# A hybrid encoder layer: bias tables under weight units, an earlier first fetch, a second norm split among output products, head norm in two parts

## The diff under test

The bias tables move into the buffers of the weight halves of units 24 and 25 (free in that stage), and are made behind the turns of units 21 and 22, with no common wait after the projection. The last unit's third group goes behind the turn of unit 22's rows. The halves of output units 24 to 26 are made during the attention over the caches. The first two weight units are fetched between the second and third modulation piece. Of the eight head norm chunks of groups 1 and 2, four are done after the first group's sums. The second norm of six tiles reads rows in place, its turns go one unit earlier, and its halves are written during group 2 over columns that are no longer read, which needs another layout of the feed-forward buffers.

```diff
-        PHASES = ["ssd", "proj_qkv", "attn_prompt", "attn_sample", "ffn"]
+        PHASES = ["ssd", "attn_prompt", "attn_sample", "ffn"]
...
-    BH = at("bias_hi", [P, NH, 256], tmpa_off, F32R)
-    BL = at("bias_lo", [P, NH, 256], xr_off + 4096, F32R)
+    BH = WH[0][:, :].rearrange("p (h n) -> p h n", h=NH)
+    BL = WL[0][:, :].rearrange("p (h n) -> p h n", h=NH)
...
-    FH = r("h2_hi", [P, KT, NA], F32R)
-    FL = r("h2_lo", [P, KT, NA], F32R)
-    GT = r("g_T", [P, FT, NA])
+    FH = [at("h2_hi", [P, KT, T], R2, F32R)]
+    FL = [at("h2_lo", [P, KT, T], R1, F32R)]
...
-        OUT_NORM_AT = [2, 3, 4, 5, 6, 7]
+        OUT_NORM_AT = [1, 2, 3, 4, 5, 6]
+        def up_bank(i):
+            return (i + 6) % 8
...
-            for c in range(4):
-                ada_in(c)
+            ada_in(0)
+            ada_in(1)
+            unit_in(0)
+            unit_in(1)
+            ada_in(2)
+            ada_in(3)
...
-            for n in range(12, 24):
+            for n in range(12, 23):
                 in_unit(n)
...
-                else:
+                elif n < 23:
                     kv_turn(n - 17)
+                if n == 21:
+                    bias_turns()
+                if n == 22:
+                    bias_s_turn()
+            in_group(23, 0)
+            in_group(23, 1)
+            kv_turn(6)
+            in_group(23, 2)
             kv_turn(7)
-            phase_end(pe, "proj_qkv")
-            pe.wait_ge(sem("bias_in"), 16 * (2 + 2 * NH))
-            for h in range(NH):
-                pe.matmul(PS[:, 6 + h // 2, (h % 2) * 256:(h % 2 + 1) * 256], C("flip"),
-                          BREV3[:, h, :] if h < 3 else BREV1[:, :], start=True, stop=True)
...
-            o_group(NH, NC)
+            o_group(NH, 2 * NH)
...
                 gate_and_add(mix_done, [GMS if 3 * g + jj == NPT else GMP for jj in range(3)], XM[g], XT_, "mix_out", "x_new")
+                if g == 0:
+                    o_group(2 * NH, NC)
...
             def x2_stats(jj):
-                ac.wait_ge(sem(f"xr_in{jj % 2}"), dma_count[f"xr_in{jj % 2}"])
-                if jj >= 2:
-                    ac.wait_ge(sem("h_turned"), 2 * (jj - 1))
-                ch(ac.activation(N2[:, jj % 2, :], XR[:, jj % 2, :], ACT.Square, accum_out=STAT[:, 48 + jj:49 + jj]))
+                ac.wait_ge(sem("x_new"), 2 * (jj + 1))
+                ch(ac.activation(N2J[:, :], X2_ROWS[jj], ACT.Square, accum_out=STAT[:, 48 + jj:49 + jj]))
...
             for n in range(12, 24):
-                w_hi(n + 2)
+                if n + 2 < N_OUT0:
+                    w_hi(n + 2)
...
+                if b < 3:
+                    w_hi(N_OUT0 + b)
                 if b >= 1:
                     attn_out(b - 1)
...
+                    if g == 2 and f >= 2:
+                        h2_split(f - 2)
...
-            ac.wait_ge(sem("out_used"), 3 * KT)
-            for jj in range(6):
-                h2_split(jj)
...
             phase_end(gp, "attn_prompt")
+            for n in range(N_OUT0, N_OUT0 + 3):
+                w_lo(n)
             phase_end(gp, "attn_sample")
...
+                    if g == 2 and f >= 2:
+                        norm_tile(0, f - 2, N2R[0], FH[0], FL[0])
-            for jj in range(6):
-                norm_tile(0, jj, N2R[0], FH[0], FL[0])
             w_lo(N_FFN0 + 2)
```

More of the change, by code:

```diff
@@ L225, in build @@
     BREV3 = at("bias_flipped_a", [P, 3, 256], brev_off)
+    BIASS = at("bias_sample", [P, 144], brev_off)
+    IDR = at("ident_r", [P, P], brev_off + 576, F32R)
     BREV1 = at("bias_flipped_b", [P, 256], xr_off + 4608)
@@ L257, in build @@
     RST = r("o_rstd", [P, NG * NH, TG])
-    ORAW = at("o_normed", [P, 4, TG], R1 + KT * T * 4 + 4096)
+    ORAW = at("o_normed", [P, 4, TG], R2 - 4 * TG * 4)
     r = Region(R1 + KT * T * 4, R2)
     X0C = r("x_new_first", [P, D])
-    r.off += 8192
+    XT_ = r("x_tmp", [P, 2, 512])
+    GMP = r("gate_prompt", [P, D])
     XA = r("x_new", [P, 3, D])
     GMS = r("gate_sample", [P, D])
-    XT_ = r("x_tmp", [P, 2, 512])
-    GMP = r("gate_prompt", [P, D])
     XM = [[XR[:, 0, :], XR[:, 1, :], X0C[:, :]]] + [[XA[:, jj, :] for jj in range(3)]] * 2
@@ L269, in build @@
     FROW = at("ffn_conv_rows", [20, 2 * DFF], R4)
-    r = Region(KEEP_END, top)
     NA = 768
-    FH = r("h2_hi", [P, KT, NA], F32R)
-    FL = r("h2_lo", [P, KT, NA], F32R)
-    GT = r("g_T", [P, FT, NA])
+    HALVES_NA = NA // TG
+    FH = [at("h2_hi", [P, KT, T], R2, F32R)]
+    FL = [at("h2_lo", [P, KT, T], R1, F32R)]
+    beside_hi = at("beside_h2_hi", [P, KT, T], R2)
+    beside_lo = at("beside_h2_lo", [P, KT, T], R1)
+    GT = [at(f"g_T{f}", [P, HALVES_NA, TG], R1 + KT * T * 4 + f * NA * 4)[:, :, :] for f in range(12)] + \
+         [at(f"g_T{f}", [P, HALVES_NA, TG], R3 + (f - 12) * NA * 4)[:, :, :] for f in range(12, 18)] + \
+         [beside_lo[:, 2 * i:2 * i + 2, NA:T] for i in range(4)]
@@ L276, in build @@
+    CV = [[beside_hi[:, 2 * i:2 * i + 2, NA:T] for i in range(2)]]
+    CG = [beside_hi[:, 4:6, NA:T]]
+    CGS = [beside_hi[:, 6:8, NA:T]]
+    r = Region(R4, top)
     FFNC = r("ffn_conv_cols", [P, 2 * FT, 20])
     FTAIL = r("ffn_conv_tails", [P, 2 * FT, 2 + 2 * NB])
-    gh_off = r.off
+    ff = r.off
+    NU2 = 2 + 256 + NB * (TS + 2)
+    UV = [at("up_val", [P, 2, NA + 2], ff), r("up_val_b", [P, 2, NU2])]
+    UG = [at("up_gate", [P, 2, NA + 2], ff + (2 * (NA + 2) * 4 + 31) // 32 * 32), r("up_gate_b", [P, 2, NU2])]
@@ L279, in build @@
+    val_b = r("val_b", [P, 2, TG])
+    CV.append([val_b[:, i, :] for i in range(2)])
+    CG.append(r("gate_b", [P, TG])[:, :])
+    CGS.append(r("gate_silu_b", [P, TG])[:, :])
+    assert r.off >= ff + 4 * (NA + 2) * 4 + 32
+    SQJ = at("squares_unread", [P, D], r.off)
     GH = [r(f"g_hi{i}", [P, TG], F32R) for i in range(2)]
     GL = [r(f"g_lo{i}", [P, TG], F32R) for i in range(2)]
[L281 to L284, removed]
@@ L301, in build @@
-    N2R = [[at(f"h2_raw{i}", [P, KT, P], off)
-            for i, off in enumerate((R4, R4 + 4096, r.off, r.off + 4096, R3, gh_off))]]
-    r = Region(KEEP_END, KEEP_END + 2 * KT * NA * 4)
+    YSQR = XR[:, 0, :]
+    N2 = at("x2_normed", [P, 2, D], ff)
+    N2J = at("x2_squares_unread", [P, D], R2 - 6144)
+    N2R = [[at(f"h2_raw{i}", [P, KT, P], R3 + 4096 * i if i < 4 else ff + 8192 + 4096 * (i - 4)) for i in range(6)]]
+    X2_ROWS = XM[0] + XM[1]
+    r = Region(R2, R3)
     FNW = r("final_norm_rows", [P, D])
@@ L305, in build @@
     FGS = r("gate_ffn_sample", [P, D])
[L306 to L310, removed]
     FG = r("gate_ffn", [P, D])
     YT_ = r("y_tmp2", [P, 2, 512])
-    FROWS = at("ffn_tail_rows", [18, 2 * DFF], h2b)
+    h2_raw_b = r("h2_raw_b", [P, 2, KT, P])
+    tail_b = at("ffn_tail_rows_b", [18, 3, 512], R2 + 16384)
+    YA = r("y_new", [P, 3, D])
@@ L315, in build @@
+    N2R.append([h2_raw_b[:, jj % 2, :, :] for jj in range(3)])
+    FH.append(at("h2_hi_b", [P, KT, T], R1, F32R)[:, :, 0:TG])
+    FL.append(at("h2_lo_b", [P, KT, T], R1, F32R)[:, :, TG:2 * TG])
+    tail_a = at("ffn_tail_rows_a", [18, KT, T], R1)
+    FROWS = [tail_a[:, q, 0:512] for q in range(8)] + [tail_b[:, q, :] for q in range(3)]
     ctx = ExitStack()
@@ L340, in build @@
         ONCE = {
-            "pe_once": ["cond_turned", "setup_turned", "dt_raw", "dt_turned", "tails_turned", "sums", "state_turned", "yo_rows", "bias_turned", "ffn_turned"],
-            "dve_once": ["cond_T", "bias_vec", "dt_by_heads", "dt_n", "dta", "sums_out", "tail_rows", "state_rows", "bias_ready", "q_blocks"],
+            "pe_once": ["cond_turned", "setup_turned", "dt_raw", "dt_turned", "tails_turned", "sums", "state_turned", "yo_rows", "bias_turned", "bias_s_turned", "ffn_turned"],
+            "dve_once": ["cond_T", "bias_vec", "dt_by_heads", "dt_n", "dta", "sums_out", "tail_rows", "state_rows", "bias_ready", "bias_s", "q_blocks"],
             "act_once": ["cond_silu", "dt_ln", "decays", "ssy_sd"],
@@ L475, in build @@
         NC = NG * NH
-        O_SUMS_BEFORE = {0: range(0, 4), 1: range(4, 6), 3: range(6, 8), 4: range(8, 10), 5: range(10, 12)}
+        O_SUMS_BEFORE = {0: range(0, 4), 1: range(4, 6), 2: range(6, 8), 3: range(8, 10), 4: range(10, 12)}
         LATE_FETCH, LATE_STATS = 2 * FT - 8, [2 * FT - 5, 2 * FT - 4]
@@ L517, in _, with unit_in @@
                 setup(LQK[:, i, :], a[n].to_broadcast([P, DK]))
-            for c in range(4):
-                ada_in(c)
+            def unit_in(n):
+                sp.dma_start(WR[:, n % 3, :].rearrange("p (k n) -> p k n", k=KT) if len(units[n].shape) == 3
+                             else WR[:, n % 3, :], units[n]).then_inc(sem(f"w_raw{n % 3}"), 16)
+            ada_in(0)
[4 more added lines that the diff above has]
+            ada_in(3)
             def pair_in(i):
@@ L529, in pair_in @@
                       .then_inc(sem(f"pair_in{i % 2}"), 16)
-            for n in range(NU):
+            for n in range(2, NU):
                 if n == 3:
@@ L541, in _ @@
                     weights_ready(sp, n - 3)
```

(120 more changed lines are left out.)

42 lines of the change are left out of this document (6 added, 36 removed).

## The computation

```python
mod = (silu(c) @ w_ada + b_ada)                       # six sections of 1024
sh_m, sc_m, g_m, sh_f, sc_f, g_f = split(mod, 6)
h = rmsnorm(x, norm_mix_w) * (1 + sc_m) + sh_m
z, xbc, dt, q, k, v = split(h @ w_in, SPLITS)
y_ssd = ssd_group(z, xbc, dt)                         # conv, scan over chunks of 64, gated norm
s = q @ k.T / 8 + rel_bias[bucket(kpos - qpos)]       # 4 heads, two maps each
o = (softmax(s[0]) - lam * softmax(s[1])) @ v         # samples: with 512 cached keys
y_att = rmsnorm(o, subln_w) * (1 - lam_init)          # "head norm"
x = x + g_m * (concat(y_ssd, y_att) @ w_out)
h = rmsnorm(x, norm_ffn_w) * (1 + sc_f) + sh_f        # "second norm"
val, gate = split(causal_conv3(h @ w_up), 2)
x = x + g_f * ((silu(gate) * val) @ w_down)
y = rmsnorm(x, final_norm_w)
```

## Baseline

| | |
|---|---|
| time, median of 3 | 1783.99 us (1776.79 to 1784.6) |
| the profiled execution | 1778.84 us, span 1777.1 us |
| TensorE matmul busy | 1639.3 us, 92% |
| VectorE busy | 994.3 us, 56% |
| ScalarE busy | 640.5 us, 36% |
| GpSimd busy | 447.2 us, 25% |
| granted TensorE clock, mean | 0.96 |
| TensorE's part of the chain that ended last | 50% |

### Its profile

How to read it: one execution, slowest core, us unless ns; L and a number is a source line. 1 busy time by engine, 2 the same in 40 slices (tenths; PEclk the granted TensorE clock), 3 DMA queues, 4 the chain that set the end, 5 groups by cost and what they waited for, 6 DMA issues and landing times.

```text
span 1777.1 us, 23446 instructions
## 1 busy us (share of the span) xinstructions
PE 1639.3 (92%) x9297; PEld 1449.5 (82%) x9297; DVE 994.3 (56%) x1567; ACT 640.5 (36%) x1155; POOL 447.2 (25%) x261
## 2 busy tenths in 40 slices
PE   5799998699998987798979999999999999999996
PEld 4688896589995665576779999999989889989875
DVE  3765318642115664444567666666547677667744
ACT  4522123211113553353333222222544454444532
POOL 0121124231210000045564333333351122112132
PEclk8899999899997998999989999999999999999998
DMA  9555110231213002736632222222264435444452
GB/s 335 164 165 181 36 27 1 54 85 36 76 61 124 1 1 72 237 108 177 230 101 74 70 60 63 69 60 87 68 182 131 138 107 154 134 163 119 142 166 69
DMA packets 164562, 192.25 MB, mean 108 GB/s; under 512 B 7858, under 2 KB 126875, under 8 KB 164416
## 3 DMA queue, kind: packets, MB, share of 16 engines
q1 hardware_dynamic: 139626, 132.11, 24.3%
q10 hardware_dynamic: 19612, 40.93, 7.2%
q0 software_dynamic: 5216, 17.71, 2.9%
HBM read 173.62 MB, written 17.11 MB: 107 GB/s over the span
## 4 chain that ended last, share of the span: by engine, by line
PE 50%; DVE 5%; DMA 3%; POOL 2%; ACT 1%; issue 1%; ACTq 0%; DVEq 0%
PE PS L628 10%; PE PS L629 10%; PE PS L630 10%; PE PS L1077 5%; PE PS L1078 5%; PE PS L1079 5%; PE PS L551 1%; DMA k_cache<-in_cache_k_dram 1%; PE PS L1006 1%; PE PS L1007 1%; PE PS L1008 1%; DMA x_rows<-x_scratch 1%; POOL h_lo L2290 1%; DVE y_new L1579 1%; DVE y_tmp L1585 1%
## 5 line engine op out<-in xcount | busy, mean ns | idle before, releaser
L2277 POOL TENSOR_TENSOR weights_lo<-weights_raw,weights_hi 128x1024 fp32r<-128x1024 f32 x103 | 268.7, 2609 | 792.3 <-ACT weights_hi L1789 792.2
L628 PE MATMUL PS<-h_hi,weights_hi 128*128 128x384 f32 x1280 | 435.9, 341 | 11.0 <-POOL h_lo L2290 7.8
L629 PE MATMUL PS<-h_lo,weights_hi 128*128 128x384 f32 x1280 | 433.2, 338 | 0.0
L630 PE MATMUL PS<-h_hi,weights_lo 128*128 128x384 f32 x1280 | 433.0, 338 | 0.0
L1789 ACT ACTIVATE weights_hi<-weights_raw 128x1024 fp32r<-128x1024 f32 x202 | 213.6, 1058 | 166.7 <-PE PS L1079 100.1
L628 PEld LDWEIGHTS PS<-h_hi,weights_hi 128*128 128x128 f32 x1280 | 243.2, 190 | 20.2 <-issue 19.8
L629 PEld LDWEIGHTS PS<-h_lo,weights_hi 128*128 128x128 f32 x1280 | 243.2, 190 | 0.0
L630 PEld LDWEIGHTS PS<-h_hi,weights_lo 128*128 128x128 f32 x1280 | 243.0, 190 | 0.0
L2404 POOL TENSOR_TENSOR g_lo<-g_T,g_hi 128x384 fp32r<-128x384 f32 x66 | 84.7, 1284 | 343.5 <-ACT g_hi L2164 343.5
L1077 PE MATMUL PS<-weights_hi,g_hi 128*128 128x512 f32 x396 | 160.2, 405 | 8.7 <-POOL g_lo L2404 5.2
L1078 PE MATMUL PS<-weights_lo,g_hi 128*128 128x512 f32 x396 | 159.0, 401 | 0.0
(11 more groups left out here) (385 smaller groups left out, 2518.3 us busy)
## 6 DMA issues: line engine op xcount, KB each, us to landing
weights_raw<-in_w_up_dram SPq DMA_DIRECT2D x88, 512.0 KB, 4.0
weights_raw<-in_w_down_dram SPq DMA_DIRECT2D x66, 512.0 KB, 4.4
w_ada_unit<-in_w_ada_dram SPq DMA_DIRECT2D x32, 512.0 KB, 5.6
weights_raw<-in_w_in_dram SPq DMA_DIRECT2D x24, 512.0 KB, 5.3
weights_raw<-in_w_out_dram SPq DMA_DIRECT2D x24, 512.0 KB, 3.8
w_ada<-in_w_ada_dram SPq DMA_DIRECT2D x4, 2048.0 KB, 20.9
k_cache<-in_cache_k_dram ACTq DMA_DIRECT2D x8, 1024.0 KB, 5.5
x_rows<-x_scratch ACTq DMA_DIRECT2D x9, 512.0 KB, 4.3
```

The costliest lines, as they stand in the source:

```text
L628: pe.matmul(out, wh, xh, start=(i == 0), stop=False)
L629: pe.matmul(out, wh, xl, start=False, stop=False)
L630: mm = pe.matmul(out, wl, xh, start=False, stop=(i == n - 1))
L2277: mark(gp.tensor_tensor(WL[n % 3][:, :], WR[:, n % 3, :], WH[n % 3][:, :].bitcast(F32), ALU.subtract), "w_lo")
```

## Forecast, written ahead of the run

TensorE, busy 92% of the span, was taken as the bound, with gains where it stands or runs slowly. Gains of 3, 8, 7 and 11 us less 4 us lost gave 25 us saved, from 1784 to 1760 us, range 1750 to 1773.

## Measured

The kernel now needs 1.5% less time.

The changed kernel took 1754.53 us, median of 4 runs (1750.43 to 1755.83), beside 1780.59 us for the kernel before on the same chip (4 runs): ratio 0.9848, 95% interval 0.982 to 0.9876, so 26.1 us less. The profiled execution took 1755.83 us, its span is 1754.0 us.

What follows compares the result with a forecast made beforehand.

Steps and rivals of the forecast that it cites:

- Fetching the first units earlier: Head: with units 0 and 1 fetched earlier, the splits fall before the scale columns; estimated 3 us saved.
- The bias tables and the border of projection and attention: End of projection: bias products move among units at full clock, last group covers a row copy; estimated 8 us saved.
- The head norm in two parts: Between output groups 0 and 1: four chunks go behind the sums; 7 us of some 10 come back.
- The second norm's splits during group 2: Ahead of the feed-forward part: splits run during group 2, without rows' trip through memory; estimated 11 us saved.
- The cached attention: Three output units split and successors fetched there, whose chain already ends on cache loads of 5 to 6 us: 4 us lost.
- The feared way to a slower kernel: Group 2: GpSimd falls behind in every unit, holds TensorE, stretches VectorE, cache loads slow; near 1797 us; slower: chance 0.03.

## Looking back

### Why the prediction was right, and which terms were not

The forecast was 25 us saved and 1760 us, in a range from 1750 to 1773 us; measured were 26.1 us saved and 1754.5 us, from 1780.6 us for the kernel before beside it. The main cause is that TensorE no longer stands at three places where it waited for other engines' work that could run earlier: before the first projection matmul (4 us of gain), at the border of projection and attention (7.9 us), and ahead of the feed-forward part (8.8 to 10.5 us). The largest part is the last, the second norm's split rows: with these splits alone put back behind output group 2 the kernel took 1764.7 us against 1750.8 us for the changed kernel in the same group of runs, and TensorE stood for 9.1 us again ahead of the first up matmul.

The parts, by stretches between fixed points of TensorE's timeline, in one trace of the kernel before and two of the changed kernel:

- **Fetching the first units earlier** was put at 3 us. The first projection matmul started at 62.6 and 62.7 us in place of 66.7 us: 4 us. With the fetch order alone put back it started at 66.7 us again, and the kernel took 1756.6 us against 1750.8 us. The mechanism was the one foreseen: the scale columns took 0.50 us with GpSimd's splits starting 4 us ahead of them, and about 2 us with the splits beginning just before them.
- **The bias tables and the border of projection and attention** were put at 8 us. The stretch over that border fell from 45.9 to 38.0 us: 7.9 us. With the products and copies alone back at the border it took 44.0 us and the kernel 1759.1 us, so 6 us of the gain is their placement. The other 1.9 us is a balance: the wait ahead of the last row turn fell from 1.74 to 0.58 us and that of 1.69 us at the common wait went, but the scores then stand behind the table copies, beside which they ran in the kernel before.
- **The head norm in two parts** was put at 7 us, and this step failed. The forecast saw that VectorE was late at the border of output groups 0 and 1, took its head norm chunks for the whole reason, and let four of eight go behind that group's sums. With the chunks in one part again, the time from the first output matmul to the first down matmul was 499.5 us, against 497.2 and 498.9 us: the two parts gave 0.6 to 2.3 us. The chunks left, and GpSimd's unit splits took their place: three of them ran for 7.9 us in one go, and VectorE's sums beside them took 2.0 us in place of 0.68 us. With those three splits cut to 64 of 1024 columns (the rest of the low halves left out) the sums took 0.68 us, the waits of 1.8 us became 0.46 us or less, and the stretch with that border fell from 85.0 and 86.0 us to 79.9 us. That is 7.2 us under the 87.1 us of the kernel before: the forecast's size was there, but GpSimd's splits held it back. What did come back at the first border was also lost in part at the second, for a reason that the forecast did not have: ScalarE issues the load of the next rows behind the moved chunks, 13 us later. In five of six traces with the chunks moved VectorE's first product there waited for these rows and began 0.2 to 4.0 us late; in these the stretch with that border took 44.3 to 47.1 us, against 43.4 us with the chunks in one part. No run moved this load alone.
- **The second norm's splits during group 2** were put at 11 us. From the first output matmul to the first down matmul the time fell from 510.5 us to 497.2 and 498.9 us. The splits put back alone make it 507.7 us, 8.8 to 10.5 us more. The forecast's size holds. What reading the rows in place gave was not separated: with the head norm's part it is at most the 2.8 us from 507.7 to 510.5 us.
- **The cached attention** was to lose 4 us to the three splits and fetches moved into it, a figure given without working. That stretch took 76.1 us before and 73.8 to 78.1 us in seven traces of the changed kernel and its variants, 75.4 us in the mean. A loss of 4 us does not show, and one of a microsecond or two would be lost in the spread of 4 us; no run took these splits out again. One cache load took 6.67 us in place of 5.81 us. The output stage behind it began 1.6 and 2.1 us sooner after its first head norm sum, which had not been counted.

So a gain that was put 5 to 6 us too high and a loss that was put 4 us too high nearly cancelled, and 4 us at the head in place of 3 us and the earlier output start made up the rest. That the sum came out within about a microsecond is in part luck.

The feared way to a slower kernel, GpSimd falling behind in every unit of group 2 with both kinds of splits, did not come: the first up matmul follows the last output matmul with no gap. The stretched VectorE that it feared did come, but at the borders of the groups and by unit splits alone: sums beside GpSimd's splits took three times as long. On that the Trainium skill, "SBUF — State Buffer", section "SBUF: two separate sides", says that VectorE and GpSimd share a pair of ports as an exclusive lock, taken for a whole instruction, when the VectorE operation has two inputs in SBUF and GpSimd's operation reads SBUF. This trace agrees: the sum with both inputs in SBUF took 2.05 us beside a split, the product with one input in PSUM 0.69 us in the same stretch.

### What to carry to other kernels

Where the matrix engine waits at the border of two stages, look for preparation that depends on nothing near the border (tables, halves of rows that are already final) and place it among matmuls that run anyway; here this gave 6 to 10 us at each of two borders, part of it because the engine then starts the next stage at full clock. When an engine is late, ask what will run beside it after its queue is shortened: a helper engine's bursts can stretch it as much as the work that was taken away. Look also for what stands behind the moved work in an engine's order: a load issued 13 us later came up to 4 us late for the next border here. Before counting a few microseconds from two traces, compare two traces of the same program, stretch by stretch.

### What the runs showed of the hardware that was not expected

Of the same program, one execution took 284.8 us and another 280.1 us from the turn of the dt rows to the first turn of a v unit, a stage of projection and state-space part. The program and TensorE's waits are the same; in one of them the granted clock of a 10 us window was 0.58, and 41 matmuls fell into it, while in the other it was 1.00, with 60 matmuls. A few microseconds before (364 to 366 us) TensorE had stood for about 0.7 us in both, yet only in one the granted clock then fell to 0.50, the level of 1.2 GHz. It differs elsewhere in this stage too: from 330 to 340 us it was 0.50 in the one and 0.67 in the other. Why is open.

VectorE's sum of two tiles of 128 × 512 takes 0.68 us alone and 2.0 to 2.9 us beside GpSimd's split of a weight unit, which itself took 2.4 us while VectorE had no sums (also back to back: 4.78 us for two) and about 2.6 us each beside them (7.64 and 7.94 us for three).
